# A two-part network on one core: the scaled update of x two tiles at a time, two tiles by GpSimd, output in four transfers

## The chip, the cores and the metric

The kernel runs on one core of a Trainium2 chip. The time is the device time of one execution, in microseconds (us). Before the change the median of three executions is 1663.98 us (1662.65 to 1668.76).

## The reference

The input x has 256 tokens of width 1024. Two layers of a first block (sparse and forgetting attention, convolved feed-forward) are followed by two layers of a second block. Of those the end of each layer matters here:

```python
def rmsnorm(x, g):
    xf = x.astype(F32)
    y = xf * lax.rsqrt(jnp.mean(xf * xf, axis=-1, keepdims=True) + EPS) * g.astype(F32)
    return y.astype(x.dtype)

# second_block
    for l in range(L):
        h = rmsnorm(x, norm_pre[l])
        ...
        x = x + rmsnorm(merged @ w_out[l], norm_post[l])
    return x
```

So the end of layer 0 holds two norms in a row: the norm of the merged product, whose result is added to x, and right behind it the norm of the new x with which layer 1 begins. The end of layer 1 is the end of the kernel.

## The kernel before, in words

All activations lie with features on the 128 partitions and tokens along the free axis: x, macc and h_val are each [128, 8, 256], eight tiles (KD = 8) of 256 fp32 values in a partition. Weights stream through a ring of 1 MB chunks that SyncE (SP) issues; every block of eight 128x128 weight tiles is split by ScalarE (ACT, w_hi, line 1562) and VectorE (DVE, w_lo, line 1894) into a high and a low part, and each product is three matmuls on TensorE (PE, lines 1269, 1270, 1275).

Every engine walks the same list of steps and does its own part of each; semaphores order the parts. The list is written out by hand in plan() and plan2(), and each engine's queue runs in that order.

At the end of a layer of the second block the steps are these. The step wo2 makes eight product tiles. ScalarE writes the square of each to h_val (line 1818) and the product times its gain to macc (line 1819). The squares are summed over features: GpSimd (POOL) adds the first five (line 1168), TensorE sums that and the other three with matrices of ones (lines 1331 and 1334). The step root makes rsq, the reciprocal root for each token, on ScalarE (lines 1601 and 1603) and VectorE (lines 1990 to 1996). Then comes the step norm with mode "z" (lines 2030 to 2036), on VectorE alone: eight products macc tile times rsq and eight sums x tile plus macc tile, each an instruction on 256 columns, the sums two products behind. Each sum counts up the semaphore x_z by one. The helper tt records all of these under line 1899.

Who waits for x_z: at the end of layer 0 ScalarE, which squares each new tile of x (line 1596) for the first norm of layer 1. For this norm TensorE sums all eight squares itself (line 1334, two matmuls for each square), as the statistics come in a row without other work between; GpSimd adds none. Behind it come root, and the norm with mode "gain", where VectorE multiplies x by gain and rsq for seven tiles (line 2022) and GpSimd for the eighth (line 2520). At the end of layer 1 it is SyncE that waits for x_z: after four tiles, and after eight, and issues a transfer of four tiles (512 KB) to the output each time (line 1230); then it waits for both to land.

ScalarE and TensorE take the tiles in the order 0 to 7.

Of the kernel before, what the change touches and what calls it, by code (L numbers as in the profile page):

```python
# [27 lines left out]
ALU = mybir.AluOpType  # L28
AX_X = mybir.AxisListType.X

P = 128
S = 256
D = 1024
KD = D // P
NT = S // P
L1 = 2
L2 = 2
# [433 lines left out]
def plan2(p, fm, plain, norm, stats, att, att_out, att_turn, x_stats):  # L471
# [72 lines left out]
    for l in range(L2):  # L544
# [125 lines left out]
        made = stats([], "z", out2)  # L670
        p.together(wos[:3])
        norm("z", None, "z", made, l=l)
        x_after = [("xz", l * KD + k + 1) for k in range(KD)]


def schedule():
# [211 lines left out]
BY_PE = 3  # L888
ADDED = KD - 1 - BY_PE
KV = KD - POOL_KT  # L890


def program(nc, weights, small, const, levels, buckets, far, x_t, mem_t, pos, scratch, out):
    p = schedule()
    ctx = ExitStack()
    with ctx:
        def sb(name, shape, dt=F32):
            return ctx.enter_context(nc.sbuf_tensor(name, shape, dt))

        def sem(name):  # L900
            return ctx.enter_context(nc.semaphore(name))
# [4 lines left out]
        x = sb("x", [P, KD, S])  # L906
# [11 lines left out]
        rsq = sb("rsq", [P, S])  # L918
# [88 lines left out]
        macc = place("macc", [P, KD, S], 64768)  # L1007
# [28 lines left out]
        vec = sem("vector_order")  # L1036
# [7 lines left out]
        rsq_ready = sem("rsq_ready")  # L1044
# [5 lines left out]
        x_norm = sem("x_normed")  # L1050
# [24 lines left out]
        stored = sem("stored")  # L1075
# [30 lines left out]
        macc_done = sem("merged_added")  # L1106
        m2_hi = sem("merged_hi_done")
        m2_lo = sem("merged_lo_done")
        x_z = sem("x_added")

        def cc(name, rows=P):
# [20 lines left out]
        def wait_ready(engine, u):  # L1132
            engine.wait_ge(ready, u.ready)
# [37 lines left out]
        def red_cols(st):  # L1171
            return range(KD) if st.part is None else range(2 * st.part, 2 * st.part + 2)

        def src_of(name):
            return {"x": x, "mem": memt, "z": macc}[name]

# [34 lines left out]
        @block.sync  # L1211
        def _(sp):
            sp.dma_start(sm[:], small).then_inc(small_in, 16)
            sp.dma_start(co[:], const).then_inc(small_in, 16)
            mods = {st.chunk: st for st in p.steps if st.kind == "mod"}
            for c, (kind, what) in enumerate(p.chunks):
                if c >= RING:

                    was, held = p.chunks[c - RING]
                    if was == "w":  # L1220
                        for b in (held, held + 1):
                            sp.wait_ge(*lo_of(b))
                    elif mods[c - RING].eng == "vector":
                        sp.wait_ge(mod_v, mods[c - RING].v + 1)
                    else:
                        wait_ready(sp, mods[c - RING].ps)
                sp.dma_start(ring[c % RING][:], weights[c]).then_inc(loaded[c % RING], 16)
            for k in range(0, KD, 4):
                sp.wait_ge(x_z, (L2 - 1) * KD + k + 4)
                sp.dma_start(out[:, k:k + 4], x[:, k:k + 4]).then_inc(stored, 16)  # L1230
            sp.wait_ge(stored, 16 * KD // 4)


        @block.tensor
        def _(pe):
# [7 lines left out]
            def wait_h(hn, k):  # L1243

                if k < KV:
                    pe.wait_ge(h_lo_v, hn * KV + k + 1)
                else:
                    pe.wait_ge(h_lo_p, hn * POOL_KT + k - KV + 1)

# [300 lines left out]
        def _(act):  # L1550
# [28 lines left out]
            def stat(st):  # L1579
                if st.k == 0:  # L1580
                    act.preload_act_table_set("natural_log_exp_and_others")
                if st.src == "z":
                    return
                if st.i == 0 and st.k == 0:
                    act.wait_ge(small_in, 32)
                if st.k == 0 and st.hn:
                    act.wait_ge(h_lo_v, st.hn * KV)
                if st.k == KV and st.hn:
                    act.wait_ge(h_lo_p, st.hn * POOL_KT)
                if st.after is None:  # L1590
                    act.wait_ge(x_in if st.src == "x" else mem_in, 16)
                elif isinstance(st.after, tuple):
                    act.wait_ge(x_norm if st.after[0] == "xn" else x_z, st.after[1])
                else:
                    wait_taken(act, st.after)
                act.activation(hb[:, st.k, :], src_of(st.src)[:, st.k, :], ACT.Square).then_inc(sq_done, 1)
# [15 lines left out]
            def norm(st):  # L1612
# [3 lines left out]
                if st.hn is not None:  # L1616
# [3 lines left out]
                    for k in HI_ORDER:  # L1620
                        if k < KV:
                            act.wait_ge(hval_v, st.hn * KV + k + 1)
# [256 lines left out]
        def _(ve):  # L1879
            own = Chain(ve, vec)  # L1880
# [17 lines left out]
            def tt(o, a, b, op):  # L1898
                return ve.tensor_tensor(o, a, b, op)  # L1899
# [106 lines left out]
            def norm(st):  # L2006
                if st.hn is not None:
                    v, hi, lo, rs, gain = output_of(st)
                    src = src_of(st.src)
                    own.wait()  # L2010

                    def part(k):
                        ve.wait_ge(h_hi, st.hn * KD + HI_ORDER.index(k) + 1)
                        shift = gain(k)[1]
                        if shift is None:
                            tt(lo[:, k, :], v[:, k, :], hi[:, k, :].bitcast(F32), ALU.subtract).then_inc(h_lo_v, 1)
                        else:
                            ve.scalar_tensor_tensor(lo[:, k, :], v[:, k, :], shift, hi[:, k, :].bitcast(F32), ALU.add,
                                                    ALU.subtract).then_inc(h_lo_v, 1)
                    for k in range(KV + 1):  # L2020
                        if k < KV and st.early is None:
                            ve.scalar_tensor_tensor(v[:, k, :], src[:, k, :], gain(k)[0], rs[:], ALU.mult,
                                                    ALU.mult).then_inc(hval_v, 1)
                        if k:
                            part(k - 1)
                if st.mode == "final":
                    for k in range(KD):
                        ve.scalar_tensor_tensor(x[:, k, :], x[:, k, :], ss("final_g", k), rsq[:], ALU.mult,
                                                ALU.mult).then_inc(x_norm, 1)
                elif st.mode == "z":  # L2030
                    for k in range(KD + 2):
                        if k < KD:
                            own.inc(tt(macc[:, k, :], macc[:, k, :], rsq[:], ALU.mult))
                        if k >= 2:
                            ve.wait_ge(vec, own.n - min(2, KD + 1 - k))
                            tt(x[:, k - 2, :], x[:, k - 2, :], macc[:, k - 2, :], ALU.add).then_inc(x_z, 1)

            def rope(st):
                for u in st.after:
# [454 lines left out]
        @block.gpsimd  # L2494
        def _(po):
            own = Chain(po, gps)
            split = [0]

            def split_to(n):

                while split[0] <= n:
                    b = split[0]
                    if b % POOL_EVERY == POOL_EVERY - 1:
                        po.wait_ge(w_hi, b + 1)
                        po.tensor_tensor(WL[:, b % SPLIT], ring_half(b), WH[:, b % SPLIT].bitcast(F32),
                                         ALU.subtract).then_inc(w_lo_p, 1)
                    split[0] += 1

            def step(ins):
                own.inc(ins)  # L2510
                own.wait()

            def norm(st):
                if st.hn is None:
                    return
                po.wait_ge(hval_v, st.hn * KV + 1)
                v, hi, lo, rs, gain = output_of(st)
                src = src_of(st.src)
                for k in range(KV, KD):
                    step(po.tensor_tensor(v[:, k, :], src[:, k, :], rs[:], ALU.mult))  # L2520
                    g, s = gain(k)
                    if st.early is not None:
                        wait_taken(po, st.early)
                    po.tensor_scalar(v[:, k, :], v[:, k, :], g, s, ALU.mult,
                                     ALU.bypass if s is None else ALU.add).then_inc(hval_p, 1)
                for k in range(KV, KD):
                    po.wait_ge(h_hi, st.hn * KD + HI_ORDER.index(k) + 1)
                    po.tensor_tensor(lo[:, k, :], v[:, k, :], hi[:, k, :].bitcast(F32), ALU.subtract).then_inc(h_lo_p, 1)

            def stat(st):  # L2530
                add_square(po, st)

            do = dict(norm=norm, stat=stat)
            for st in p.steps:

                if st.kind == "stat":
                    do[st.kind](st)
                split_to(st.upto)
                if st.kind != "stat" and st.kind in do:
                    do[st.kind](st)  # L2540
# [18 lines left out]
```

## Time and profile before

| | value |
|---|---|
| median of three executions | 1663.98 us (1662.65 to 1668.76) |
| the profiled execution's own time | 1672.67 us |
| its span, first to last instruction | 1670.9 us |
| mean granted TensorE clock in it | 0.961 |
| TensorE busy | 94% |
| VectorE busy | 69% |
| ScalarE busy | 49% |
| GpSimd busy | 3% |

The profile is of one execution; times in its rows are us from the span's start, unless a unit is given. TensorE, VectorE, ScalarE, GpSimd and SyncE are PE, DVE, ACT, POOL and SP in it. A name like L1899 is a line of the kernel, often that of a helper. Matmuls are pipelined and overlap in the rows; so do consecutive instructions of VectorE, by about 0.08 us. Durations on GpSimd are rough. An arrow in brackets names what ended the idle time before an instruction.

### The profile page before, as it was taken

Reading aid. Unit: us, or ns where it says so; the run is one execution under the profiler, and the core shown is the slowest. Engines: PE = TensorE matmul, PEld = TensorE weight load, DVE = VectorE, ACT = ScalarE, POOL = GpSimd, SP = SyncE. Lnnn points to the kernel's source line nnn. Section 1 sums busy time; section 2 is a strip of 40 time slices with the busy share of each in tenths; the row PEclk is TensorE's granted clock in tenths of the full one; section 3 lists DMA queues with packets and bytes.
Section 4 is the critical chain, followed back from the end, with each engine's and each line's share of the span. In section 5 each row is a group of like instructions: output and inputs, shape, how many; then the busy total and the mean of one; then the engine's idle time right before and its main releaser. Section 6 shows DMA issues by size and latency. Waiting matters only on the chain. (4 is left out here: it accounts for less than half of the span.)

```text
span 1670.9 us, 31558 instructions
## 1 busy us (share of the span) xinstructions
PE 1568.5 (94%) x12768; PEld 1495.0 (89%) x12768; DVE 1149.1 (69%) x2178; ACT 821.1 (49%) x1493; POOL 57.4 (3%) x60
## 2 busy tenths in 40 slices
PE   5989998999998899999999989999999798999997
PEld 4878998999987888998999988899999788998997
DVE  5665456788535674467887676977877659777874
ACT  3533544565434434445555554464445654644453
POOL 1000001000000000010000110000000100000000
PEclk8987999999998989999999999999999999999999
DMA  9642455465564444454655543253345432543430
GB/s 396 248 151 111 194 194 185 152 228 202 190 265 167 163 176 173 182 202 145 228 208 184 193 172 134 102 194 134 127 177 177 152 126 102 183 146 129 175 127 25
DMA packets 42047, 288.87 MB, mean 173 GB/s; under 512 B 4624, under 2 KB 6672, under 8 KB 7472
## 3 DMA queue, kind: packets, MB, share of 16 engines
q1 hardware_dynamic: 38880, 280.83, 45.2%
q10 hardware_dynamic: 3024, 6.03, 1.0%
q8 instruction: 102, 1.67, 0.4%
q14 instruction: 41, 0.34, 0.1%
HBM read 284.75 MB, written 2.10 MB: 172 GB/s over the span
## 5 line engine op out<-in xcount | busy, mean ns | idle before, releaser
L1894 DVE TENSOR_TENSOR w_lo<-ring,w_hi 128x1024 fp32r<-128x1024 f32 x436 | 526.6, 1229 | 314.7 <-ACT w_hi L1562 313.4
L1269 PE MATMUL bank<-h_hi,w_hi 128*128 128x256 f32 x2256 | 642.1, 292 | 11.3 <-ACT h_hi L1627 7.4
L1270 PE MATMUL bank<-h_hi,w_lo 128*128 128x256 f32 x2256 | 631.8, 287 | 0.0
L1275 PE MATMUL bank<-h_lo,w_hi 128*128 128x256 f32 x2256 | 583.7, 287 | 0.0
L1562 ACT ACTIVATE w_hi<-ring 128x1024 fp32r<-128x1024 f32 x436 | 447.5, 1052 | 94.6 <-PE bank L1275 93.7
L1269 PEld LDWEIGHTS bank<-h_hi,w_hi 128*128 128x128 f32 x2256 | 443.1, 196 | 23.8 <-issue 20.3
L1270 PEld LDWEIGHTS bank<-h_hi,w_lo 128*128 128x128 f32 x2256 | 443.5, 197 | 0.5 <-issue 0.5
L1275 PEld LDWEIGHTS bank<-h_lo,w_hi 128*128 128x128 f32 x2256 | 414.2, 196 | 0.2
L1269 PE MATMUL bank<-a_hi,w_hi 128*128 128x256 f32 x352 | 99.8, 284 | 0.0
L1270 PE MATMUL bank<-a_hi,w_lo 128*128 128x256 f32 x352 | 98.7, 280 | 0.0
L1275 PE MATMUL bank<-a_lo,w_hi 128*128 128x256 f32 x352 | 98.6, 280 | 0.0
L1307 PE MATMUL bank<-w_hi,h_hi 128*128 128x256 f32 (+1 forms) x304 | 88.4, 294 | 5.5 <-ACT h_hi L1627 4.6
L1308 PE MATMUL bank<-w_lo,h_hi 128*128 128x256 f32 (+1 forms) x304 | 87.3, 291 | 0.0
L1269 PE MATMUL bank<-y_hi,w_hi 128*128 128x256 f32 x304 | 83.6, 281 | 0.0
L1270 PE MATMUL bank<-y_hi,w_lo 128*128 128x256 f32 x304 | 82.9, 279 | 0.0
L1313 PE MATMUL bank<-w_hi,h_lo 128*128 128x256 f32 (+1 forms) x304 | 82.5, 289 | 0.0
L1275 PE MATMUL bank<-y_lo,w_hi 128*128 128x256 f32 x304 | 78.9, 281 | 0.0
L1738 ACT ACTIVATE conv_a<-bank,sm 128x256 f32<-128x256 f32 x44 | 24.8, 564 | 104.7 <-PE bank L1275 104.7
L1350 PE MATMUL bank<-ring,c_wide 128*32 128x256 f32 x736 | 52.2, 405 | 19.8 <-DMA ring<-weights 19.8
L1269 PEld LDWEIGHTS bank<-a_hi,w_hi 128*128 128x128 f32 x352 | 66.7, 189 | 3.3 <-issue 3.3
L1307 PEld LDWEIGHTS bank<-w_hi,h_hi 128*128 128x128 f32 x304 | 61.0, 201 | 8.9 <-issue 7.6
L1270 PEld LDWEIGHTS bank<-a_hi,w_lo 128*128 128x128 f32 x352 | 66.6, 189 | 0.0
(334 smaller groups left out, 2407.2 us busy)
## 6 DMA issues: line engine op xcount, KB each, us to landing
ring<-weights SPq DMA_DIRECT2D x266, 1024.0 KB, 4.9
pos_bias<-scratch ACTq DMA_DIRECT2D x4, 512.0 KB, 5.9
x<-x_t ACTq DMA_DIRECT2D x1, 1024.0 KB, 6.1
scratch<-line ACTq DMA_DIRECT2D x1, 1024.0 KB, 8.8
mem_x<-mem_t ACTq DMA_DIRECT2D x1, 1024.0 KB, 6.4
out_t<-x SPq DMA_DIRECT2D x2, 512.0 KB, 2.7
co<-const SPq DMA_DIRECT2D x1, 462.0 KB, 6.5
levels_f<-levels ACTq DMA_DIRECT2D x1, 448.0 KB, 11.2
```

Source lines behind the costliest of these rows:

```text
L1269: pe.matmul(to, WH[:, b % SPLIT, o, :], hi[:, k, :], start=(i == 0), stop=False)
L1270: pe.matmul(to, WL[:, b % SPLIT, o, :], hi[:, k, :], start=False, stop=False)
L1275: last = pe.matmul(to, WH[:, b % SPLIT, o, :], lo[:, k, :], start=False, stop=(i == n - 1))
L1307: pe.matmul(o, q, WH[:, s:s + m.n, k, :], start=(k == 0), stop=False)
L1308: pe.matmul(o, q, WL[:, s:s + m.n, k, :], start=False, stop=False)
L1313: last = pe.matmul(o, q, WH[:, s:s + m.n, k, :], start=False, stop=(k == KD - 1))
L1350: m = pe.matmul(to[q:q + 32, 0:256], cpad[:, k, :], w[:, k, :], start=(k < 4), stop=(k >= 4), tile_position=(0, q))
L1562: act.activation(WH[:, b % SPLIT], ring_half(b), ACT.Copy).then_inc(w_hi, 1)
L1738: act.activation(to[:, st.j % 3, :], bank[u.bank][:, 0:S], ACT.Identity, scale=ss(("conv_w", st.l, 2), c), bias=ss(("conv_b", st.l), c)).t ...
L1894: ve.tensor_tensor(WL[:, b % SPLIT], ring_half(b), WH[:, b % SPLIT].bitcast(F32), ALU.subtract).then_inc(w_lo_v, 1)
```

## The change

Three things change, all in or behind the norm step with mode "z".

VectorE takes six of the eight tiles (ZV = 6), two tiles at once: three products and three sums on 512 columns instead of eight and eight on 256. The sums run one product behind, and each counts x_z up by two. For the products rsq is read through a view that repeats it for both tiles.

GpSimd takes tiles 6 and 7: for each a product and then a sum on 256 columns, with a wait for its own product between. The sums count up a new semaphore, x_zp. GpSimd does this as soon as rsq is ready.

The output leaves in four transfers of two tiles (256 KB) instead of two of four; the last one waits for GpSimd's semaphore. ScalarE's squares at the end of layer 0 wait on x_z for tiles 0 to 5 and on x_zp for 6 and 7.

```diff
-        x_after = [("xz", l * KD + k + 1) for k in range(KD)]
+        x_after = [("xz", l)] * KD
...
+ZV = KD - 2
...
+        x_zp = sem("x_added_by_gpsimd")
         x_z = sem("x_added")
...
+        def wait_added(engine, l, k):
+            if k < ZV:
+                engine.wait_ge(x_z, l * ZV + k + 1)
+            else:
+                engine.wait_ge(x_zp, l * (KD - ZV) + k - ZV + 1)
...
-            for k in range(0, KD, 4):
-                sp.wait_ge(x_z, (L2 - 1) * KD + k + 4)
-                sp.dma_start(out[:, k:k + 4], x[:, k:k + 4]).then_inc(stored, 16)
-            sp.wait_ge(stored, 16 * KD // 4)
+            for k in range(0, KD, 2):
+                wait_added(sp, L2 - 1, k + 1)
+                sp.dma_start(out[:, k:k + 2], x[:, k:k + 2]).then_inc(stored, 16)
+            sp.wait_ge(stored, 16 * KD // 2)
...
-                    act.wait_ge(x_norm if st.after[0] == "xn" else x_z, st.after[1])
+                    if st.after[0] == "xn":
+                        act.wait_ge(x_norm, st.after[1])
+                    else:
+                        wait_added(act, st.after[1], st.k)
...
                 elif st.mode == "z":
-                    for k in range(KD + 2):
-                        if k < KD:
-                            own.inc(tt(macc[:, k, :], macc[:, k, :], rsq[:], ALU.mult))
-                        if k >= 2:
-                            ve.wait_ge(vec, own.n - min(2, KD + 1 - k))
-                            tt(x[:, k - 2, :], x[:, k - 2, :], macc[:, k - 2, :], ALU.add).then_inc(x_z, 1)
+                    r2 = rsq[:, None, :].broadcast_to([P, 2, S])
+                    n = ZV // 2
+                    for i in range(n + 1):
+                        if i < n:
+                            own.inc(tt(macc[:, 2 * i:2 * i + 2, :], macc[:, 2 * i:2 * i + 2, :], r2, ALU.mult))
+                        if i:
+                            two = slice(2 * i - 2, 2 * i)
+                            ve.wait_ge(vec, own.n - (1 if i < n else 0))
+                            tt(x[:, two, :], x[:, two, :], macc[:, two, :], ALU.add).then_inc(x_z, 2)
...
             def norm(st):
+                if st.mode == "z":
+                    po.wait_ge(rsq_ready, st.i + 1)
+                    for k in range(ZV, KD):
+                        step(po.tensor_tensor(macc[:, k, :], macc[:, k, :], rsq[:], ALU.mult))
+                        po.tensor_tensor(x[:, k, :], x[:, k, :], macc[:, k, :], ALU.add).then_inc(x_zp, 1)
```

## Rows read from the trace of the kernel before

**Rows 1.** The page's busy shares: busy us, share of the span, instructions.

```profile
PE 1568.5 (94%) x12768; PEld 1495.0 (89%) x12768; DVE 1149.1 (69%) x2178; ACT 821.1 (49%) x1493; POOL 57.4 (3%) x60
```

**Rows 2.** Timeline of TensorE in the seam: start, us, engine line op, idle before.

```profile
1322.36 5.38 PE L1334 MATMUL sums<-h_val,co 128*128 128x256 f32 x16 [5.09 <-ACT h_val L1596]
1331.37 0.36 PE L1269 MATMUL bank<-h_hi,w_hi 128*128 128x256 f32 x1 [3.63 <-ACT h_hi L1629]
```

**Rows 3.** The chain that ended last, in order of time, from 1660 on: start, us.

```profile
1662.34 1.10 DVE macc L1899 x3
...
1667.12 0.33 DVEq L896
1667.45 0.34 DVE x L1899
```

**Rows 4.** SyncE's last issue; landing of out_t; DMA busy tenths in 40 slices of 1664.5 to 1671.

```profile
1667.82 0.34 SPq L1230 DMA_DIRECT2D out_t<-x  x1
...
DMA to landing us min/median/max: 2.7/2.7/2.7
...
DMA  0000000000000899999991000699999994000000
```

**Rows 5.** VectorE on 512 columns, both inputs in SBUF: a line's group, the timeline.

```profile
L1899 DVE TENSOR_TENSOR hg_exp<-hg_cum x32: 682/685/693, 1116.8 to 1556.4; 128x512 f32<-128x512 f32 x32
...
1496.92 1.29 DVE L1899 TENSOR_TENSOR hg_exp<-hg_cum 128x512 f32<-128x512 f32 x2
```

**Rows 6.** Timeline of VectorE and GpSimd where both work in SBUF.

```profile
290.59 0.81 POOL L2520 TENSOR_TENSOR h_val<-x,rsq 128x256 f32<-128x256 f32 x1 [7.87 <-DVE h_val L2022]
291.51 0.84 POOL L2524 TENSOR_SCALAR h_val<-h_val,gain,modv 128x256 f32<-128x256 f32 x1
...
932.02 0.74 POOL L1168 TENSOR_TENSOR mean<-mean,h_val 128x256 f32<-128x256 f32 x1 [2.36 <-ACT h_val L1596]
932.05 1.79 DVE L1894 TENSOR_TENSOR w_lo<-ring,w_hi 128x1024 fp32r<-128x1024 f32 x1
...
934.17 1.21 DVE L1894 TENSOR_TENSOR w_lo<-ring,w_hi 128x1024 fp32r<-128x1024 f32 x1
934.23 1.75 POOL L1168 TENSOR_TENSOR mean<-mean,h_val 128x256 f32<-128x256 f32 x1 [1.46 <-ACT h_val L1596]
...
935.30 1.76 DVE L1894 TENSOR_TENSOR w_lo<-ring,w_hi 128x1024 fp32r<-128x1024 f32 x1
```

**Rows 7.** Timeline of VectorE, ScalarE and GpSimd in the seam.

```profile
1320.28 1.09 DVE L1899 TENSOR_TENSOR macc<-macc,rsq 128x256 f32<-128x256 f32 x3
1321.29 0.42 DVE L1899 TENSOR_TENSOR x<-x,macc 128x256 f32<-128x256 f32 x1
...
1324.64 1.09 DVE L1899 TENSOR_TENSOR x<-x,macc 128x256 f32<-128x256 f32 x3
...
1325.09 1.15 ACT L1596 ACTIVATE h_val<-x 128x256 f32<-128x256 f32 x3 [0.25 <-DVE x L1899]
1327.78 0.47 ACT L1601 ACTIVATE guess<-sums,co 128x256 f32<-128x256 f32 x1 [1.53 <-PE sums L1334]
...
1330.84 0.81 POOL L2520 TENSOR_TENSOR h_val<-x,rsq 128x256 f32<-128x256 f32 x1 [19.78 <-DVE h_val L2022]
```

**Rows 8.** TensorE's sums in the seam; busy time by stretch with PEclk, the granted clock.

```profile
1325.01 1.22 PE L1334 MATMUL sums<-h_val,co 128*128 128x256 f32 x3
...
1326.28 1.03 PE L1334 MATMUL sums<-h_val,co 128*128 128x256 f32 x4
...
core 0: us, PE busy (x) PEld busy (x) DVE busy (x) ACT busy (x) POOL busy (x), PEclk, DMA share, GB/s
...
1323.00:1324.00 1.00, 1.00 (x4) 0.82 (x3) 1.00 (x5) 0.66 (x2) 0.00 (x0) 0.50 0.08 16
...
1326.00:1328.00 2.00, 1.74 (x9) 1.18 (x7) 0.00 (x0) 0.47 (x2) 0.00 (x0) 1.00 0.00 0
...
1334.00:1336.00 2.00, 2.00 (x11) 2.00 (x11) 2.00 (x6) 0.88 (x4) 0.82 (x1) 0.50 0.00 0
1336.00:1338.00 2.00, 2.00 (x19) 2.00 (x18) 0.71 (x2) 0.41 (x1) 0.00 (x0) 0.98 0.00 0
```

## The prediction

> **What bounds the kernel now.** I read the page's busy shares first: TensorE (PE) is busy 94% of the span [rows 1]. So the kernel as a whole is a TensorE kernel, and a change to elementwise work pays only where TensorE stands still. The changed code runs twice: in the seam between the two layers of the second block, and at the very end. In the seam TensorE is idle 5.09 us ahead of its next sums and 3.63 us after them [rows 2]; at the end it has nothing left to do. Next I read the chain that ended last, in order of time [rows 3]: from 1662.34 to 1667.79 it is DVE alone, 16 instructions (8 multiplies of macc by rsq, 8 additions to x), and behind it one output transfer. The transfer's rows [rows 4] give its issue at 1667.82 and 2.7 us to landing, so 1670.5; about 0.4 us to the end of the span at 1670.9 remain. So what is at stake is 5.45 us of DVE work plus 2.7 us of transfer at the end, and the same 5.45 us in the seam with its followers: ScalarE (ACT) squares, TensorE sums, the root.
>
> **Fewer, wider DVE instructions.** Of 16 instructions on 256 columns six are left, on 512. The old ones follow each other at 0.335 us (0.42 long, overlapped: in the chain [rows 3] 1667.12 and 1667.45); 16 of them make 15 x 0.335 + 0.42 = 5.45 us. A 512-wide tensor_tensor with both inputs in SBUF lasts 0.68 to 0.69, and two in a row 1.29 [rows 5], thus a pitch of 0.61. Six make 5 x 0.61 + 0.68 = 3.73 us. The multiply reads rsq through a repeated view, of which before has no 512-wide row; I take the same 0.61. Alone this would end the DVE part 1.72 us sooner.
>
> **The four GpSimd instructions.** Two multiplies and two additions on 256 columns. Unhindered, a multiply takes 0.81, an addition 0.74, and from an instruction's end to one that waited for it pass 0.11 [rows 6]; with 0.1 us for each of three handovers and an assumed 0.15 us to start they would end 3.55 us after DVE begins, under DVE's 3.73. But they aren't unhindered. The same group shows both engines at additions or subtractions in SBUF [rows 6]: a DVE w_lo instruction, 1.21 where it began first, lasts 1.79 if the GpSimd addition began 0.03 us ahead of it (1.76 for the next; I take +0.56), and when DVE began 0.06 ahead the GpSimd addition lasts 1.75, not 0.74, ending 0.6 us after that DVE instruction; and the next DVE instruction, begun at 935.30 while GpSimd was still waiting, lasts 1.76. So the two take turns, one instruction at a time, and GpSimd gets its turn even where DVE's next instruction is ready. The lengths are not hidden beside each other but added: 6 x 0.61 of DVE and 4 x 0.56 of GpSimd, +0.07 for the tail, 5.97 us. That is 0.52 us more than the 5.45 of before.
>
> The Trainium skill, in "SBUF — State Buffer", Who interferes with whom, says that a DVE instruction with two SBUF inputs and a GpSimd instruction that reads SBUF exclude each other, the loser fully blocked for the whole instruction. That speaks against this change, and the trace agrees (1.79 against 1.21). By that sentence the DVE block is 5.97 us; were it not so here, 3.73.
>
> With t counted from DVE's first multiply, in turns: multiply 1 ends 0.61, GpSimd 1.17, multiply 2 1.78, GpSimd 2.34, first addition 2.95 (+0.07), GpSimd 3.51, multiply 3 4.12, GpSimd's last 4.68, second addition 5.29, third 5.90 (+0.07). In before the first added tile is there at 1321.71 (t = 1.43) and the last at t = 5.45 [rows 7]: now the first comes 1.6 us later and the last 0.52 later.
>
> **The end.** Output was issued twice, 512 KB each; now it is four times 256 KB: at t = 3.0, 5.4, 6.0, and the fourth (its GpSimd tiles are done at 4.7) behind the third on SP's queue, whose issue takes 0.34, at 6.34. In the DMA row each of the two transfers fills some 8 of 40 slices of a 6.5 us window [rows 4], so 512 KB pass in about 1.3 us of the 2.7, 256 KB in 0.65. Bounds for the fourth's landing: from its own issue 6.34 + 2.05 = 8.39; if three transfers from 5.4 on pass back to back, some 8.75. Before: 5.48 + 2.7 = 8.18. I take 8.73, thus +0.55 (range +0.3 to +0.9, the latter with one more 0.34 of issue). The extra issues cost nothing else, since SP has only these left.
>
> By the fit of the Trainium skill, "DMA: Bandwidth & Descriptors" (about 2.0 us fixed plus bytes over 436 GB/s), 512 KB would land after an estimated 3.2 us and 256 KB after 2.6. The trace has 2.7 for 512 KB, and that is used; by the page's figure the end would come out at 6.34 + 2.6 = 8.94 against 8.68, +0.26.
>
> **The seam.** Here ACT squares each tile as it comes (0.42 long, 0.365 pitch where it doesn't wait: three in 1.15, [rows 7]) and TensorE sums the eight squares itself, two matmuls each. GpSimd has no addition of squares to do in this norm, so its four instructions delay nothing queued behind them; its next job is at 1330.84, after 19.78 us idle [rows 7]. New squares: pair one at 3.1 and 3.5, pair two at 5.4 and 5.8, pair three at 6.2 and 6.5, GpSimd's tiles (ready since 4.7, but behind in ACT's order) at 6.9 and 7.3, the last ending at 7.68, against 1326.24 (t = 5.96) before: +1.7 us. TensorE: in before its 16 matmuls begin at t = 2.08 and end at 7.46, eight of them at a pitch of 0.436 (3.49 us to the one at 1325.85, the third in the row at 1325.01; granted clock 0.50, the 1.2 GHz level) and eight at 0.216 (four in 1.03, 0.38 each; granted clock 1.00, 2.4 GHz) [rows 8]. So it was TensorE, not the squares, that ended this part (squares ready at 5.96, sums at 7.46). Now it begins at 3.6: four matmuls at 0.436 to 5.34, idle to 5.95, four more to 7.69, eight at 0.216 to 9.42, +0.16 tail = 9.58: +2.1 us. The count of eight at the lower level is taken over from before. If all those after the wait run at the upper level, the last square decides, 7.75 + 0.43 + 0.16 = 8.35, +0.9; if all at the lower, 5.95 + 12 x 0.436 + 0.16 = 11.3, +3.9. Root, h values and the first matmuls then follow as before.
>
> **The sum.** +2.1 (seam) + 0.55 (end) = +2.65 us, 0.16%. The profiled execution took 1672.67 us (span 1670.9 and 1.77 around it), so it would take 1675.3. The median of the runs is 8.7 us below it; the same difference on 1663.98 gives 1666.6.
>
> **Rivals.**
> A, turns of one instruction as above: +2.65, 1666.6. For it: [rows 6]. Chance 0.57.
> B, the two engines overlap. DVE ends at 3.73, GpSimd at 3.55. End: issues at 3.75 and 4.1, 3.75 + 2.7 = 6.45 against 8.18, -1.7. Seam: squares from 1.97, TensorE from 2.45, eight matmuls at 0.436 to 5.94, eight at 0.216 to 7.67, +0.16: still +0.4, since the first pair comes later than the first tile did and TensorE bounds. Total -1.3, 1662.7. Against it: 1.79 for 1.21. Chance 0.12.
> C, DVE keeps its turn while it has work queued. It ends at 3.73 and GpSimd's four run behind it, to 6.9. End: fourth issue at 7.0, + 2.1 to 2.7 = 9.1 to 9.7, +1.2. Seam: last square at 7.4, sums at 8.0, +0.5. Total +1.7, 1665.7. Against it: the DVE instruction of 935.30, adjacent to the one before, that GpSimd got ahead of. Chance 0.14.
> D, the seam's clock is kinder (upper level after the wait): +0.9 + 0.55 = +1.4, 1665.4. Chance 0.11.
> E, slower by over 0.5%, the other side of no change that can be told: TensorE's longer pause in the seam keeps its clock at 1.2 GHz far into the next stage. The sums ran at a pitch of 0.436 there and of 0.216 at 2.4 GHz, half the speed, so 8.3 us are lost in 16.5 us at the lower level while TensorE decides; that is the point from which this rival counts, and then the median is 1674.9 or more (8.3 on top of 1666.6). For it: the pause does grow. Against: in before the clock is at 0.50 in 1334 to 1336 and 0.98 in the next 2 us [rows 8], so the lower level lasts a few us. Chance 0.04.
> That the change doesn't do what it says (the repeated view of rsq makes each wide multiply as slow as two narrow ones) is three times 0.06 us, twice: inside A. The remaining 0.02 is for faster by over 0.5%, for which I have no mechanism.
>
> **Range and chances.** A difference of under 0.5% (8.3 us) can't be told from no change in this kernel: its own three runs lie 6.1 us apart. A to D (0.57 + 0.12 + 0.14 + 0.11) are all within that. Faster by over 0.5%: 0.02; within: 0.94; slower (E): 0.04. The range runs from B less the runs' own 1.3 us below their median, 1661.4, to A with its upper bounds (+3.9, +0.9: 1668.8) and half of the 4.8 us by which the highest run stands over the median, 1671.2.
>
> **What would show each step.** In the profile after: DVE's block from first multiply to last addition 5.9 to 6.0 us at both places (B and C: 3.7), single DVE instructions of about 1.2 us rather than 0.68 where GpSimd has its turn, GpSimd instructions over 1 us; four issues of out_t, the last two 0.35 apart, the last landing about 8.7 us after the first multiply; in the seam the last square ending 7.7 us after the first multiply, ScalarE's Ln at 9.6 rather than 7.5. The prediction is wrong if the GpSimd instructions last 0.74 to 0.81 while DVE's last 0.68, if the seam's sums end at or before 7.5 us, or if stages outside the two places move by more than the runs' own spread.

## The result, and the profile after

The changed kernel takes 1668.05 us (median of 20 executions) against 1663.0 us (20 executions of the kernel before). The ratio is estimated at 1.0029, with a 95% interval of 1.0018 to 1.0040: slower by some 4.8 us (the bare medians lie 5.05 apart), which is well under the 0.5% named in the prediction, but clear of zero.

The profiled execution of the changed kernel took 1667.93 us, with a span of 1666.1, and is thus 4.7 us *shorter* than that of before. That tells nothing of the change: the seam begins at 1310.93 here and at 1320.28 before, and none of the code ahead of it was touched. Where single executions differ by that much, lengths have to be counted from a point inside the trace. Three are used from here on, all from the first multiply of the update: the **block** (to the end of VectorE's last addition), the **tail** (at the end of the kernel, to the end of the span) and the **seam** (between the layers, to ScalarE's first copy to mq_t). In before they are 5.45, 1670.9 - 1662.34 = 8.56 and 1339.03 - 1320.28 = 18.75 us. (mq_t is the first product of layer 1 that ScalarE copies out. The span is given to a tenth, so a tail is good to 0.05.)

The timeline of the changed kernel at its end, VectorE and GpSimd, then SyncE's four issues, and the landing of the output:

```profile
1656.34 1.82 DVE L1910 TENSOR_TENSOR macc<-macc,rsq 128x512 f32<-128x512 f32 x2
1658.09 1.21 DVE L1910 TENSOR_TENSOR x<-x,macc 128x512 f32<-128x512 f32 x1
1659.22 1.21 DVE L1910 TENSOR_TENSOR macc<-macc,rsq 128x512 f32<-128x512 f32 x1
1660.35 1.81 DVE L1910 TENSOR_TENSOR x<-x,macc 128x512 f32<-128x512 f32 x2
...
1656.48 1.14 POOL L2531 TENSOR_TENSOR macc<-macc,rsq 128x256 f32<-128x256 f32 x1 [11.06 <-DVE rsq L2007]
1657.69 1.05 POOL L2532 TENSOR_TENSOR x<-x,macc 128x256 f32<-128x256 f32 x1
1658.71 1.17 POOL L2531 TENSOR_TENSOR macc<-macc,rsq 128x256 f32<-128x256 f32 x1
1659.96 1.05 POOL L2532 TENSOR_TENSOR x<-x,macc 128x256 f32<-128x256 f32 x1
...
1659.32 0.35 SPq L1238 DMA_DIRECT2D out_t<-x  x1
...
1661.59 0.34 SPq L1238 DMA_DIRECT2D out_t<-x  x1
...
1662.19 0.33 SPq L1238 DMA_DIRECT2D out_t<-x  x1
...
1662.57 0.46 SPq L1238 DMA_DIRECT2D out_t<-x  x1
...
DMA to landing us min/median/max: 2.5/2.6/3.2
```

Rows with x2 hold two instructions. Four of VectorE's six last 1.21 us where [rows 5] had 0.69; the first, which began ahead of GpSimd, and the last, after GpSimd had finished, last 0.69 and 0.68. GpSimd's four last 1.05 to 1.17, where alone they took 0.74 to 0.81 [rows 6]. The block is 5.82 us, 0.37 more than with sixteen instructions. The last transfer is issued 6.23 after the first multiply and lands 3.2 later, where before it was 5.48 and 2.7; the tail is 9.76, 1.2 more than before: 0.7 by the later issue and 0.5 by the longer landing.

The seam, ScalarE and TensorE, then TensorE's granted clock (column PEclk) by stretch; rows 2, 7 and 8 hold the same of before, and two lines of before's next stage follow:

```profile
1313.97 0.72 ACT L1607 ACTIVATE h_val<-x 128x256 f32<-128x256 f32 x2 [3.79 <-DVE x L1910]
1316.18 1.95 ACT L1607 ACTIVATE h_val<-x 128x256 f32<-128x256 f32 x6 [1.49 <-DVE x L1910]
1321.11 0.47 ACT L1612 ACTIVATE guess<-sums,co 128x256 f32<-128x256 f32 x1 [2.98 <-PE sums L1342]
...
1332.97 0.38 ACT L1779 ACTIVATE mq_t<-bank 128x256 f32<-128x256 f32 x1 [3.25 <-PE bank L1283]
...
1314.54 6.54 PE L1342 MATMUL sums<-h_val,co 128*128 128x256 f32 x16 [6.62 <-ACT h_val L1607]
...
1318.00:1319.00 1.00, 1.00 (x4) 0.73 (x4) 0.00 (x0) 0.13 (x1) 0.00 (x0) 0.50 0.00 0
1319.00:1320.00 1.00, 1.00 (x4) 0.82 (x3) 0.00 (x0) 0.00 (x0) 0.00 (x0) 0.58 0.00 0
...
1324.00:1326.00 2.00, 1.30 (x6) 1.33 (x7) 1.91 (x4) 0.91 (x3) 1.83 (x2) 0.50 0.00 0
1326.00:1328.00 2.00, 2.00 (x11) 2.00 (x11) 2.00 (x6) 1.47 (x4) 0.60 (x2) 0.50 0.00 0
1328.00:1330.00 2.00, 2.00 (x12) 2.00 (x11) 1.85 (x5) 0.83 (x2) 0.26 (x1) 0.50 0.00 0
1330.00:1332.00 2.00, 2.00 (x18) 2.00 (x18) 0.18 (x1) 0.00 (x0) 0.00 (x0) 0.98 0.00 0
```

```profile
1331.00:1332.00 1.00, 0.63 (x5) 0.55 (x5) 0.91 (x3) 0.51 (x2) 0.90 (x2) 1.00 0.00 0
1332.00:1333.00 1.00, 1.00 (x8) 0.88 (x7) 1.00 (x3) 0.42 (x1) 0.72 (x1) 0.82 0.00 0
```

The last square ends 7.20 us after the first multiply (before 5.96), ScalarE's Ln (the row guess<-sums, with which the root begins) starts at 10.18 (before 7.50), and mq_t comes at 22.04 (before 18.75): 3.3 us more. TensorE runs its sums at the 1.2 GHz level nearly to their end, and the next stage from its first matmul (1324.70) to about 1330; in before the next stage began at 2.4 GHz (1331.37) and fell only after 1332. From mq_t to the first multiply at the end it is 323.4 us, as before (323.3). In these two traces the changed places so cost 1.2 + 3.3 = 4.5 us.

### The profile page after: what moved, and what is told of

Read it like the earlier page. It is cut to its first block and busy times, and to the rows that moved or that the text cites. A ratio compares the mean times of both kernels' runs of the same rounds, so it can differ in the third digit from the quotient of the medians.

```text
span 1666.1 us, 31554 instructions
## 1 busy us (share of the span) xinstructions
PE 1562.3 (94%) x12768; PEld 1489.4 (89%) x12768; DVE 1150.0 (69%) x2158; ACT 820.1 (49%) x1493; POOL 66.2 (4%) x68
```

## The experiments

Each kernel up to those with a busy TensorE was executed once, with the profiler; its trace is read, not its time. The four in the table at the end were timed over 12 executions each.

**Pairs alone.**

```diff
-ZV = KD - 2
+ZV = KD
...
-            for k in range(0, KD, 2):
+            for k in range(0, KD, 4):
```

> The pairs alone: VectorE updates all eight tiles in pairs, GpSimd none, output in two transfers as before. I read three lengths, all counted from the first multiply of the update: the block (to the end of the last addition; before 5.45, after 5.82), the tail (to the end of the span; before 8.56, after 9.76), the seam (to the first copy to mq_t; before 18.75, after 22.04). Exclusion theory (VectorE is slow in the changed kernel only because it takes turns with GpSimd): block 7 x 0.61 + 0.68 = 4.95, tail 4.95 + 3.1 = 8.1, seam some 19.2 (TensorE begins its sums 0.4 later and decides). Rival (the wide instructions or the repeated view of rsq are slow by themselves, about 1.2 us as in the changed kernel): block over 8 us.

Block 4.90, tail 7.95; VectorE's instructions on 512 columns, with the repeated view of rsq too:

```profile
1659.05 1.29 DVE L1910 TENSOR_TENSOR macc<-macc,rsq 128x512 f32<-128x512 f32 x2
1660.26 0.68 DVE L1910 TENSOR_TENSOR x<-x,macc 128x512 f32<-128x512 f32 x1
1660.86 0.68 DVE L1910 TENSOR_TENSOR macc<-macc,rsq 128x512 f32<-128x512 f32 x1
```

So neither width nor view is slow; the rival falls. The seam, however, was 20.75 us in this execution, 2.0 more than before and 1.5 more than expected, although the last square ended at 5.68, 0.3 earlier than before. This is taken up below.

**GpSimd alone.** Tiles 6 and 7 by GpSimd, the other six by VectorE one at a time, two transfers.

```diff
+                    for k in range(ZV + 2):
+                        if k < ZV:
+                            own.inc(tt(macc[:, k, :], macc[:, k, :], rsq[:], ALU.mult))
+                        if k >= 2:
+                            ve.wait_ge(vec, own.n - min(2, ZV + 1 - k))
+                            tt(x[:, k - 2, :], x[:, k - 2, :], macc[:, k - 2, :], ALU.add).then_inc(x_z, 1)
```

> GpSimd's share alone: tiles 6 and 7 by GpSimd as in the change, VectorE the other six one tile at a time, output in two transfers. Exclusion theory: block 11 x 0.335 + 0.42 = 4.1, and 4 turns of GpSimd at 0.52 each on top, 6.2; tail 9.3. Rival (the engines overlap for short instructions): block 4.1, tail 7.2.

Block 6.22 us, for 4.1 computed without GpSimd: 0.53 for each of its four instructions. Instructions of 0.41 stretch to 0.94 while GpSimd works, and are 0.41 again after its last:

```profile
1657.70 0.78 POOL L2531 TENSOR_TENSOR x<-x,macc 128x256 f32<-128x256 f32 x1
1657.82 0.94 DVE L1912 TENSOR_TENSOR macc<-macc,rsq 128x256 f32<-128x256 f32 x1
1658.68 0.41 DVE L1912 TENSOR_TENSOR x<-x,macc 128x256 f32<-128x256 f32 x1
```

The tail was 9.91, not 9.3: both transfers are now issued late, at 5.6 and 6.2 after the first multiply, and the second lands after 3.3 us.

**GpSimd writes only.** It writes a constant over tiles 6 and 7, so this kernel leaves their update out.

```diff
-                        step(po.tensor_tensor(macc[:, k, :], macc[:, k, :], rsq[:], ALU.mult))
-                        po.tensor_tensor(x[:, k, :], x[:, k, :], macc[:, k, :], ALU.add).then_inc(x_zp, 1)
+                        step(po.memset(macc[:, k, :], 0.5))
+                        po.memset(x[:, k, :], 0.5).then_inc(x_zp, 1)
```

> The changed kernel, but GpSimd's four instructions only write (a constant over tiles 6 and 7 of macc and x, so the update of those two tiles is left out). If it is GpSimd's reading of SBUF that excludes VectorE's second input: block 5 x 0.61 + 0.68 = 3.73, tail 7.3 to 7.6. If any GpSimd instruction on SBUF takes a turn: block 5.8 as in the changed kernel.

Block 3.70, tail 7.65 (0.05 over the range expected for it). GpSimd's four instructions run in the middle of VectorE's and cost it nothing:

```profile
1657.35 1.29 DVE L1910 TENSOR_TENSOR macc<-macc,rsq 128x512 f32<-128x512 f32 x2
1657.47 0.31 POOL L2531 MEMSET macc<- 128x256 f32 x1 [11.04 <-DVE rsq L2007]
1657.84 0.31 POOL L2532 MEMSET x<- 128x256 f32 x1
1658.08 0.31 POOL L2531 MEMSET macc<- 128x256 f32 x1
1658.45 0.31 POOL L2532 MEMSET x<- 128x256 f32 x1
1658.57 0.68 DVE L1910 TENSOR_TENSOR x<-x,macc 128x512 f32<-128x512 f32 x1
```

It is the reading that excludes, as the Trainium skill has it in "SBUF — State Buffer", Who interferes with whom (a GpSimd instruction that only writes doesn't contend with a VectorE instruction of two SBUF inputs); the trace agrees, 0.68 against 1.21.

**Transfers.** The kernel before with four transfers (shown), and the changed kernel with two:

```diff
-            for k in range(0, KD, 4):
-                sp.wait_ge(x_z, (L2 - 1) * KD + k + 4)
-                sp.dma_start(out[:, k:k + 4], x[:, k:k + 4]).then_inc(stored, 16)
+            for k in range(0, KD, 2):
+                sp.wait_ge(x_z, (L2 - 1) * KD + k + 2)
+                sp.dma_start(out[:, k:k + 2], x[:, k:k + 2]).then_inc(stored, 16)
```

> The kernel before with its output in four transfers of two tiles, nothing else. If the longer landing of the changed kernel's last transfer (about 3.1 us against 2.7) comes only from standing close behind the third (0.38 us), then here, 0.67 apart, it lands 2.1 to 2.5 after its issue and the tail is 8.0 to 8.4. If transfers of 256 KB are slower by themselves, 3.1 again and a tail of 9.0.

> The changed kernel with its output in two transfers as before. Tail (first multiply of the last update to the end of the span): 5.82 + 0.03 + 2.7 + 0.4 = 8.95 if the four transfers cost the changed kernel 0.8 of its 9.76; 9.7 or more if they were free.

Before with four: tail 8.54 (8.56 with two), between the two outcomes foretold, 8.0 to 8.4 and 9.0. Changed kernel with two: tail 9.58 (9.76 with four), not the 8.95 expected. The landings, first of before with four, then of the changed kernel with two:

```profile
DMA to landing us min/median/max: 2.5/2.5/2.7
```

```profile
DMA to landing us min/median/max: 2.7/3.0/3.4
```

So the number of transfers is worth 0.2 us at most, and most of the longer landing is neither their size nor their count. It is when the data become free: in before, half the output is issued 3.5 us after the first multiply; in the changed kernel three quarters of it are issued between 5.25 and 6.23, and queue up: its four transfers land 2.5, 2.5, 2.8 and 3.2 us after their issues. Two other kernels bear this out: the last transfer of before with four, issued 0.67 behind the third, lands after 2.7, and that of the kernel whose GpSimd only writes, 0.38 behind the third, after 3.1. A lone transfer of 256 KB lands after 2.5, only 0.2 sooner than one of 512 KB.

**The clock.** TensorE kept busy in the seam by extra products whose results nobody uses, in the changed kernel (14 ahead of the sums and 8 ahead of the next stage), in before and with pairs alone (11 and 8, as shown):

```diff
+            def idle(n):
+                to = claim(next(st.ps for st in p.steps if st.kind == "p2" and st.what == "mq" and st.l == 1))
+                for _ in range(n):
+                    pe.matmul(to[:, 0:S], ones, one2, start=True, stop=True)
             def root(st):
+                gains[0] += st.mode == "gain"
+                if st.mode == "gain" and gains[0] == 2:
+                    idle(11)
             def norm(st):
+                if st.mode == "gain" and st.l == 1:
+                    idle(8)
```

> The changed kernel with TensorE kept busy in the seam: 14 extra products of constants ahead of the sums and 8 ahead of the next stage, into a bank that the next stage overwrites; all results stay as they are. Clock theory (about 1.8 us of the seam's longer time is TensorE at 1.2 GHz for longer, in the sums and in the next stage): sums end at about 8.2 after the first multiply rather than 10.2, the next stage starts at 2.4 GHz, seam 22.0 less 2 less 1.5 = 18.5. Rival (the seam is long because squares come late, the clock doesn't matter): seam within 0.5 of 22.0.

> The kernel before with TensorE kept busy in the seam (11 and 8 extra products). Clock theory: sums end 6.0 + 0.6 = 6.6 after the first multiply rather than 7.5, next stage 1.5 shorter, seam 18.75 less 2.4 = 16.3. Rival: seam 18.75.

> Pairs on VectorE for all eight tiles, no GpSimd, two transfers, and TensorE kept busy in the seam. If both theories hold: last square at 5.8, sums end 6.5, seam 16.2; tail 8.1 as with the pairs alone. This would be below both kernels. Rival: the extra products delay the real ones and the seam is 19 or more.

The granted clock is 1.00 throughout the seam in all three. The changed kernel, then before: Ln, mq_t, and the first 19 us.

```profile
1322.26 0.47 ACT L1624 ACTIVATE guess<-sums,co 128x256 f32<-128x256 f32 x1 [1.42 <-PE sums L1352]
...
1332.68 0.38 ACT L1791 ACTIVATE mq_t<-bank 128x256 f32<-128x256 f32 x1 [1.79 <-PE bank L1283]
...
1313.63:1332.63 19.00, 16.99 (x95) 14.24 (x93) 13.97 (x24) 6.78 (x18) 7.08 (x7) 1.00 0.12 50
```

```profile
1316.91 0.47 ACT L1613 ACTIVATE guess<-sums,co 128x256 f32<-128x256 f32 x1 [0.92 <-PE sums L1344]
...
1327.34 0.38 ACT L1780 ACTIVATE mq_t<-bank 128x256 f32<-128x256 f32 x1 [1.80 <-PE bank L1275]
...
1310.03:1329.03 19.00, 16.64 (x89) 12.77 (x87) 13.93 (x35) 9.02 (x22) 2.62 (x3) 1.00 0.12 50
```

The seam falls to 19.05 in the changed kernel (sums end at 8.6), 17.31 in before (6.9) and 17.26 with pairs (6.8). All three were expected 0.5 to 1.1 shorter; before's next stage, for one, won 0.8 us and not 1.5. At the same clock the changed seam is 19.05 - 17.31 = 1.74 longer: its last square ends 1.24 later, and its sums end 1.4 us behind that square and not 0.9. The other 1.6 of the 3.3 us in the profile is clock.

That share is not fixed. Against its seam with a busy TensorE, the seam of before lost 1.3 to 1.5 us to the clock in three traces; the changed seam lost 3.0 in two (the changed kernel's, and that of the change in the seam only, below) and 1.2 in the kernel with two transfers, less than before. The seam of pairs lost 3.5 once and 1.6 once. The first ten and the next ten us of the seam, of before and of the changed kernel:

```profile
1320.28:1330.28 10.00, 5.38 (x16) 4.16 (x16) 7.26 (x21) 4.12 (x10) 0.00 (x0) 0.83 0.24 95
1330.28:1340.28 10.00, 7.74 (x48) 7.33 (x48) 6.34 (x14) 4.46 (x11) 2.61 (x3) 0.83 0.00 0
```

```profile
1310.93:1320.93 10.00, 6.32 (x16) 4.49 (x16) 5.82 (x6) 2.67 (x8) 4.38 (x4) 0.66 0.23 96
1320.93:1330.93 10.00, 6.37 (x33) 6.26 (x33) 8.13 (x18) 4.10 (x10) 2.69 (x3) 0.66 0.00 0
```

The first ten have 0.83 in all three traces of before's seam code and 0.66 in all three of the changed one; where the lower level falls in them, on sums or on idle time, differs. The second ten have 0.66, 0.66 and, with two transfers, 0.83. That TensorE's longer pause ahead of the sums (6.6 us for 5.1) makes the difference is likely, but no run isolates it: pairs, with the same pause of 5.6 in both executions, had 0.66 in one and 0.83 in the other.

In before, at 17.31 for 18.75, busy TensorE won 1.4 in the seam, but from mq_t to the first multiply at the end that execution took 324.85 us, not 323.3, and one stretch of it had a clock of 0.83 where before had 1.00 (10 us each, beginning 20 us after the first multiply):

```profile
1330.00:1340.00 10.00, 10.00 (x73) 9.78 (x70) 4.88 (x12) 5.51 (x13) 0.00 (x0) 0.83 0.28 107
```

```profile
1340.25:1350.25 10.00, 9.42 (x77) 9.11 (x78) 6.24 (x13) 6.82 (x16) 0.00 (x0) 1.00 0.30 107
```

The first line is of before with busy TensorE, the second of before. That the extra products cause such a loss is not shown. With the same products in the same seam, the third kernel of the next table took 322.2 us there, and 1.00 in that stretch; the changed kernel took 323.0 and pairs 324.5. Without extra products the length is 322.1 to 323.4 in ten traces.

**Each half of the change, and a kernel meant to beat both.** The change at the end only, in the seam only, and then: seam as before with 11 and 8 extra products, pairs without GpSimd at the end. For these the update asks for its layer:

```diff
+                    if st.l == 1:
+                        r2 = rsq[:, None, :].broadcast_to([P, 2, S])
...
+                    else:
+                        for k in range(KD + 2):
...
-                if st.mode == "z":
+                if st.mode == "z" and st.l == 1:
```

> The change at the end of the kernel only; the seam between the layers stays as before. By the two profiles (tail 9.76 against 8.56) this is +1.2 us, ratio 1.0007. The seam's clock should be as before (sums end 7.4 to 7.5 after the first multiply, seam 18.6 to 18.8). Rival: the whole measured difference (4.8 us) comes from the end, ratio 1.003.

> The change in the seam only; at the end the update and the two transfers stay as before. Seam of 20.3 to 22.0 as in the two executions of the changed seam code, tail 8.56: +1.7 to +3.3 us, ratio 1.001 to 1.002. Rival: the seam's loss is made up later in the layer (as part of what busy TensorE saved was given back): stretch from the first multiply in the seam to that at the end 342 as before.

> A kernel meant to be below both: the seam as before with 11 and 8 extra products, at the end pairs on VectorE for all eight tiles and two transfers, no GpSimd. Tail 7.95 (-0.6). The seam 17.3 (-1.4), of which the runs so far gave up to all back later in the layer: ratio 0.9987 (nothing given back) to 0.9997 (all).

> Pairs on VectorE for all eight tiles, in the seam and at the end, no GpSimd, two transfers, timed. Tail -0.6. Seam: in the single look it was 20.75, 2.0 longer than before, though the last square was ready 0.3 earlier. If TensorE's later start of the sums (2.4 against 2.1 after the first multiply) and its clock decide, again 19.5 to 21: ratio 1.0005 to 1.001. If that was chance, seam 18.7 and ratio 0.9996.

| kernel | ratio to before | 95% interval | block, end | tail | seam |
|---|---|---|---|---|---|
| change at the end only | 1.0004 | 0.9985 to 1.0023 | 5.82 | 9.81 | 18.77 |
| change in the seam only | 1.0010 | 0.9992 to 1.0028 | 5.46 | 8.58 | 22.08 |
| end pairs, busy TensorE | 0.9986 | 0.9970 to 1.0003 | 4.91 | 7.99 | 17.32 |
| pairs, no GpSimd | 0.9998 | 0.9978 to 1.0018 | 4.91 | 8.04 | 18.90 |

In the traces the two halves part cleanly: the end costs 1.2 and the seam 3.3 us, each where the change stands and nowhere else. Nor is the seam's loss made up later: from the first multiply in the seam to that at the end it is 345.4 us with the change in the seam only, and 342.1 in before. By the times of whole executions none of the four can be told from before, nor the halves from each other; that the end alone costs the whole difference (1.003) lies outside its interval. The third kernel's traced parts are 0.6 (tail) and 1.4 (seam) shorter; its ratio leans the same way, but its interval holds 1. It is the best candidate, not a shown gain.

The last kernel is the same as that of the first experiment, and its seam came out at 18.90, not 20.75. ScalarE's Ln started 8.82 after the first multiply in the one and 7.75 in the other, with the last square at 5.7 in both. TensorE's sums, first execution and second:

```profile
1317.51 6.24 PE L1342 MATMUL sums<-h_val,co 128*128 128x256 f32 x16 [5.56 <-ACT h_val L1607]
```

```profile
1314.53 5.16 PE L1342 MATMUL sums<-h_val,co 128*128 128x256 f32 x16 [5.56 <-ACT h_val L1607]
```

The changed seam varies in the same way: 22.04, 20.29 (in the kernel with two transfers) and 22.08. That of before gave 18.75, 18.61 (with four transfers) and 18.77.

## Why the prediction was right or wrong, point by point

**Taking turns.** Right, and shown: the two engines alternate instruction by instruction, at both places. GpSimd ended 4.67 us after the first multiply (foretold 4.68) and VectorE at 5.82 (5.97). The price of a turn was 0.52, not 0.56: a GpSimd instruction on 256 columns costs VectorE more than the 0.335 us in which VectorE does the same work itself, so the share given to GpSimd lengthens the block (4.90 with pairs alone). Rivals B (overlap) and C (VectorE first, GpSimd behind) are out by the same rows, and the kernel whose GpSimd only writes shows the block that B stands for: 3.70, computed 3.73.

**The end.** Right in sign, under-sized: +0.55 foretold, +1.2 measured, outside the range of +0.3 to +0.9 given for it. The issue came at 6.23 (6.34 foretold). What failed is the landing: 2.05 to 2.4 us after the last issue in the prediction, 3.2 in the trace. The step took 0.65 off for half the bytes, and a lone half-size transfer is only 0.2 quicker; and it let three transfers pass back to back at 0.65 each, where the trace has their landings at 7.7, 8.6 and 9.4, some 0.9 and 0.8 apart.

By the fit of the Trainium skill, "DMA: Bandwidth & Descriptors", Anatomy of one DMA — SWDGE (gpsimd) path, which the page gives for transfers issued from GpSimd, lone transfers of 256 and 512 KB would land after an estimated 2.6 and 3.2 us. From SyncE the traces have 2.5 and 2.7: they agree for the small one, and for the large one the measurement decides.

**The seam.** The squares came at 7.20 (7.68: six in a row run at a pitch of about 0.31, not 0.365). That TensorE and not the squares would end the part was right: its sums began at 3.61 (3.6), and the Ln came at 10.18 (9.58). The count of eight matmuls at 1.2 GHz was too low here: some twelve of the sixteen ran at that level, which rose only after 1319. That is 0.6 us of the miss. The other 0.6 is the sentence that root, h values and first matmuls "follow as before": the next stage ran at the lower level from its first matmul on, 8.3 us from there to mq_t for 7.7 before. Seam +3.3 instead of +2.1 in this trace, +1.5 in another execution of the same seam code. So both misses lie in the clock, and how much the clock costs differs between executions; rival D, the kinder clock, is no other mechanism but a better draw of this one.

**The sum.** +2.65 foretold; +4.5 in the profile, of which the clock's share in the seam (1.6) differs between executions; 4.8 (3.0 to 6.7) by the ratio. The measured median, 1668.05, lies in the range, and slower by under 0.5% was the forecast class. It lies only 1.4 us from the forecast 1666.6, and part of that is luck: the difference was under-sized by 2.2 us, and the median of 20 executions of before is 1 us below that of the three it was added to. What more than the two places could add to the difference of the medians is open: the two halves, timed alone, sum to 1.0014, which their intervals can't tell from 1.0029. One of the prediction's signs of being wrong, that a stage outside the two places moves by more than the three runs' spread of 6.1 us, did appear: the seam began 9.35 us earlier. The code ahead of it is the same, and 20 executions of before alone lie 10.4 us apart, so that sign was set too close.

**Rival E** (the lower clock lasts long): the lower level did cover more of the seam and of the next stage than in before, but it was gone by 1330 and cost 1.6 us more than in before, not 8. That the longer pause makes it is not shown, as said above.

## What to carry to other kernels

Before a share of VectorE's elementwise work goes to GpSimd, look whether VectorE would read two operands from SBUF while GpSimd reads there: in this kernel their lengths then added, each GpSimd instruction cost VectorE more than it took off it, and wider instructions on VectorE alone cut the block from 5.45 to 4.90 us. Where a consumer takes tiles one by one, a pair of tiles comes as late as its second half: in the seam pairs won nothing (17.26 for 17.31 us with TensorE busy; 18.90 and 20.75 for 18.75 without), at the end they won 0.6. The output's first transfers should leave early, as transfers issued close together land later. In a stretch where TensorE waits, work out its later matmuls at both clock levels, and count lengths from a point inside the trace when single executions differ by more than the change.

## What the runs showed of the hardware that was not expected

A GpSimd instruction that only writes SBUF cost VectorE nothing (0.68 us beside it), one that reads cost it 0.52 to 0.53. A lone transfer of 256 KB to the output lands 2.5 us after its issue, one of 512 KB 2.7; the last of a group issued close together lands after 3.1 to 3.4. With TensorE idle alike, the granted clock in the seam fell at different moments: the first 2 us after the first multiply had 1.00 in the profile of the changed kernel and 0.50 in that of the same seam code with two transfers, and the next stage began at the lower level in one and at the upper in the other:

```profile
1310.93:1312.93 2.00, 0.00 (x0) 0.00 (x0) 2.00 (x3) 0.00 (x0) 1.79 (x2) 1.00 0.94 393
...
1322.93:1324.93 2.00, 0.23 (x1) 0.26 (x2) 1.84 (x5) 0.81 (x2) 0.86 (x1) 0.58 0.00 0
```

```profile
1307.11:1309.11 2.00, 0.00 (x0) 0.00 (x0) 2.00 (x3) 0.00 (x0) 1.79 (x2) 0.50 0.97 406
...
1319.11:1321.11 2.00, 1.26 (x8) 1.18 (x9) 1.91 (x5) 0.86 (x3) 1.79 (x2) 0.92 0.00 0
```

The seams of these two executions of one piece of code are 1.75 us apart, and the rest of the layer, which has the same code in every kernel, took 322.1 to 323.4 us without extra products and 322.2 to 324.8 with them. So what extra products win in a seam (1.4 us) is of the size by which the rest varies, and only the time of the whole kernel over many executions can tell.
